# Two mixes reorganised in a two-block transformer layer: where a weight is split, which engine gates, how often a Fourier mix is folded, and when its tables and keys are loaded

### What does this kernel compute?

```python
def first_block(x, ...):
    z = rmsnorm(x, norm_pre_g) @ w_in                  # q, k, v, gates, convolution parts
    for window, dilation in ((128, 1), (512, 4), (2048, 16)):
        o_i, lse_i = dilated_window_attn(q, k, v, window, dilation)
    mix_w = softmax(stack(lses), axis=0)               # shares of the three patterns
    attn_out = sum(mix_w * outs) * silu(g_attn)
    y = concatenate([attn_out, conv_out]) @ w_out
    return x + rmsnorm(y, norm_post_g)

def fourier_mix(u, w_f, b_f):                          # 8 groups of 64 channels
    mixed = fft2(ug, axes=(tokens, channels of the group), norm="ortho").real
    return einsum('bsgc,gcd->bsgd', mixed, w_f) + b_f

def second_block(x, ...):
    u_f, q, k, v = split(modulated_norm(x) @ w_in_2)
    y = concatenate([fourier_mix(u_f), windowed_gqa(q, k, v, rel_bias, sink)]) @ w_out_2
    x = x + g1 * y
    return x + g2 * expert_choice_moe(modulated_norm(x))
```

### Which lines change?

- w_out is no longer loaded whole and split at the start of MixOut. Eight blocks of 128 rows are loaded, copied on ScalarE and subtracted on VectorE at even distances during Attend. Its parts and the dilated tiles get other memory for that.
- MixOut: the gate goes from GpSimd to VectorE; the residual is added in two halves of 512 columns; the turn of tile t + 1 stands between the two halves of the product of tile t; the work of ScalarE and VectorE on a tile is reordered.
- Fourier: folded tokens are parted into even and odd ones, and the outputs into quarters, so that each product runs over four blocks of 128 tokens and 512 outputs instead of eight and 1024. The quarters are put together on VectorE, partly from SBUF.
- Tables of Fourier are loaded during MixIn; keys, values, bias and the first queries of Attend2 are loaded during Fourier. Attend2 and Residual2 get their tiles from shared memory, with the same arithmetic.

```diff
-        self.dilated = {n: pair(f"at_by{PATTERNS[n][1]}") for n in range(1, NP3)}
+
+        by, raw = (tile[:, :, :].rearrange("p a b -> p (a b)") for tile in wide.tiles)
+        self.dilated = {n: tuple(by[:, i * S:(i + 1) * S] for i in (2 * n - 2, 2 * n - 1)) for n in range(1, NP3)}
+        self.raws = [raw[:, i * D:(i + 1) * D] for i in range(2)]
...
+    def w_block(self, j):
+
+        every = self.duos // (ND + 1)
+        return j // every - 1 if j % every == 0 and 1 <= j // every <= ND else None
...
+            k = self.w_block(j)
+            if k is not None:
+                w.wait_ge(self.wo_in[k % 2], k // 2 + 1)
+                w.e.activation(self.w_out.hi[:, k, :], self.raws[k % 2], ACT.Copy).then_inc(self.wo_hi.h, 1)
...
+            k = self.w_block(j - 1)
+            if k is not None:
+                w.wait_ge(self.wo_hi, k + 1)
+                w.e.tensor_tensor(self.w_out.lo[:, k, :], self.raws[k % 2], self.w_out.hi[:, k, :].bitcast(F32),
+                                  ALU.subtract).then_inc(self.wo_lo.h, 1)
...
-            if j == self.per // 2:
-                self.wide.sp_load(w, self.core.io["w_out"], self.wide_in)
+            k = self.w_block(j + 4)
+            if k is not None:
+                w.wait_ge(self.wo_lo, k - 1)
+                w.e.dma_start(self.raws[k % 2], self.core.io["w_out"][k * P:(k + 1) * P, :]).then_inc(self.wo_in[k % 2].h, 16)
...
     def pe(self, w):
         self.pe_turn(w, 0)
         for t in range(NT):
+            self.pe_output(w, t, 0)
             if t + 1 < NT:
                 self.pe_turn(w, t + 1)
-            self.pe_output(w, t)
+            self.pe_output(w, t, 1)
...
     def act(self, w):
         w.e.dma_start(self.g_post[:, :], self.core.io["norm_post_g"].partition_broadcast(P)).then_inc(self.g_in.h, 16)
-        for i in range(ND // 4):
-            self.wide.act_split(w, self.w, D, i, self.wide_in, self.w_hi)
         self.act_shares(w, 0)
-        for i in range(ND // 4, ND // 2):
-            self.wide.act_split(w, self.w, D, i, self.wide_in, self.w_hi)
+        self.act_conv(w, 0)
+        self.act_shares(w, 1)
         self.act_turn(w, 0)
-        self.act_shares(w, 1)
-        self.act_shares(w, 2)
         for t in range(NT):
             if t + 1 < NT:
+                self.act_conv(w, t + 1)
+            if t + 2 < NT:
+                self.act_shares(w, t + 2)
+            self.act_square(w, t, 0)
+            if t + 1 < NT:
                 self.act_turn(w, t + 1)
-            if t + 3 < NT:
-                self.act_shares(w, t + 3)
-            self.act_output(w, t)
+            self.act_square(w, t, 1)
...
     def dve(self, w):
+        self.dve_least(w, 0)
         self.dve_shares(w, 0)
         self.dve_combine(w, 0)
-        for i in range(ND // 4, ND // 2):
-            self.wide.split_lo(w, self.w, D, i, self.w_hi, self.w_lo["dve"])
+        self.dve_conv(w, 0)
+        self.dve_least(w, 1)
         self.dve_turn(w, 0)
         self.dve_shares(w, 1)
         self.dve_combine(w, 1)
-        self.dve_shares(w, 2)
         w.wait_ge(self.g_in, 1)
-        for t in range(NT):
+        for t in range(NT + 1):
+            if t + 1 < NT:
+                self.dve_conv(w, t + 1)
+            if t + 2 < NT:
+                self.dve_least(w, t + 2)
+            if t >= 1:
+                self.dve_output(w, t - 1)
             if t + 1 < NT:
                 self.dve_turn(w, t + 1)
             if t + 2 < NT:
+                self.dve_shares(w, t + 2)
                 self.dve_combine(w, t + 2)
-            if t + 3 < NT:
-                self.dve_shares(w, t + 3)
-            self.dve_output(w, t)
-
-    def dve_shares(self, w, t):
+
...
+        w.wait_ge(self.a_turned, 2 * (t - 1))
+        e.tensor_tensor(self.attns[t % 2][:, :], part[0][:, :], self.gate_in[t % 2][:, :], ALU.mult).then_inc(self.gated.h, 1)
...
-        self.pool_gate(w, 0)
-        self.pool_gate(w, 1)
         for t in range(NT):
-            if t + 2 < NT:
-                self.pool_gate(w, t + 2)
             self.pool_output(w, t)
-
...
-        w.wait_ge(self.y1_out, 2 * t + 2)
         w.wait_ge(self.x_st[t % 2], t // 2)
         w.wait_ge(self.x_in[t % 2], t // 2 + 1)
-        w.e.tensor_tensor(self.xo[t % 2][:, :], self.y1[:, :], self.mx[t % 2][:, :], ALU.add).then_inc(self.x_out.h, 1)
+        for h in range(2):
+            cols = slice(h * BANK, (h + 1) * BANK)
+            w.wait_ge(self.y1_out, 2 * t + h + 1)
+            w.e.tensor_tensor(self.xo[t % 2][:, cols], self.y1[:, cols], self.mx[t % 2][:, cols], ALU.add).then_inc(self.x_out.h, 1)
 
...
+                self.tables.dve_clear(w, self.w_lo, ND // 2)
...
+                if t == 3:
+                    self.tables.sp_load(w)
...
+    def sp_load(self, w):
...
+        for i in range(4):
+            w.e.dma_start(self.dft[i], io["t_dft"][i].rearrange("(t p) k -> p t k", p=P)).then_inc(done.h, 16)
...
+    def pool_load(self, w):
+        self.pool_q(w, 0, self.q01_in)
+        w.e.dma_start(self.kz[0], self.core.s_kT2[:, 0:HD, :]).then_inc(self.k_in.h, 16)
+        for to in range(2):
+            w.e.dma_start(self.kz[1][to * HD:(to + 1) * HD, :], self.core.s_kT2[1 - to, HD:2 * HD, :]).then_inc(self.k_in.h, 16)
+        self.pool_q(w, 1, self.q01_in)
...
+    def sp_load(self, w, rows_st):
+        w.e.dma_start(self.v, self.core.s_v2.rearrange("(t p) c -> p t c", p=P)).then_inc(self.v_in.h, 16)
+        skew = bass.AP(self.core.s_bias.tensor, P - 1, [[4 * P - 1, P], [P * 4 * P, NH2], [1, SPAN]])
+        w.wait_ge(rows_st, 1)
+        w.e.dma_start(self.bias, skew).then_inc(self.bias_in.h, 16)
...
     def pe_transform(self, w, c):
+
         te, to = self.tok[c % 2]
+        t, NB = self.t, self.NB
         w.wait_ge(self.act_out, self.act_at["fold", c])
...
+        for name, tile, first, table in (("D", to, NB, 3), ("B", te, NB, 1), ("C", to, 0, 2), ("A", te, 0, 0)):
+            bank = self.pe_bank(w, name, c)
+            if name == "A":
+                w.e.matmul(bank[:, :], self.mid[0:1, c % 2, :], t.alt, start=True, stop=False)
+            for n in range(NB):
+                end = w.e.matmul(bank[:, :], tile[:, first + n, :], t.dft[table][:, n, :],
+                                 start=n == 0 and name != "A", stop=n == NB - 1)
+            end.then_inc(self.prod[name].h, 1)
+            if name == "D":
+
+                bank = self.pe_bank(w, "half", c)
+                for n in range(NB):
+                    w.e.matmul(bank[:, 1:2], to[:, NB + n, :], t.altc, start=n == 0, stop=n == NB - 1)
+                for n in range(NB):
+                    w.e.matmul(bank[:, 0:1], te[:, n, :], t.altc, start=n == 0, stop=False)
+                w.e.matmul(bank[:, 0:1], self.mid[0:1, c % 2, :], t.alt[0:1, 0:1], start=False, stop=True).then_inc(self.half_prod.h, 1)
...
+    def act_second(self, w, c):
+        b, d = self.b, self.d
+        w.wait_ge(self.dve_out, self.dve_at.get(c - 1, 0))
+        w.wait_ge(self.prod["D"], c + 1)
+        w.e.activation(d[:, 0:BANK], self.banks[self.use["D", c] % 8][:, :], ACT.Copy).then_inc(self.act_out.h, 1)
+        w.wait_ge(self.half_prod, c + 1)
+        w.e.activation(d[:, BANK:], self.banks[self.use["half", c] % 8][:, 1:2], ACT.Copy).then_inc(self.act_out.h, 1)
+        w.wait_ge(self.prod["B"], c + 1)
+        w.e.activation(b[:, :], self.banks[self.use["B", c] % 8][:, :], ACT.Copy).then_inc(self.act_out.h, 1)
...
     def dve_fold(self, w, c):
         e, u, (ev, od) = w.e, self.us[c % 2], self.eo
         w.wait_ge(self.u_in[c % 2], c // 2 + 1)
-        w.wait_ge(self.tok_prod, c * (2 * self.NH_T // 4 + 1) - 1)
-        e.tensor_tensor(ev[:, 1:], u[:, 1:HALF], u[:, S - 1:HALF:-1], ALU.add)
-        e.tensor_tensor(od[:, 1:], u[:, 1:HALF], u[:, S - 1:HALF:-1], ALU.subtract)
-        e.tensor_copy(ev[:, 0:1], u[:, 0:1])
-        e.memset(od[:, 0:1], 0.0).then_inc(self.folded.h, 1)
+        w.wait_ge(self.tok_prod, c * 5 - 1)
+        for tile, op in ((ev, ALU.add), (od, ALU.subtract)):
+            e.tensor_tensor(tile[:, 0, 1:], u[:, 2:HALF:2], u[:, S - 2:HALF:-2], op)
+            e.tensor_tensor(tile[:, 1, :], u[:, 1:HALF:2], u[:, S - 1:HALF:-2], op)
+        e.tensor_copy(ev[:, 0, 0:1], u[:, 0:1]).then_inc(self.folded.h, 1)
 
     def dve_transform(self, w, c):
...
+        out, bias = self.mixT[:, c, :], self.t.bias[:, c:c + 1]
+        b, d, ab, cd = self.b, self.d, self.ab, self.cd
+        bank = lambda name: self.banks[self.use[name, c] % 8]
+        e, done = w.e, self.dve_out
+        w.wait_ge(self.rows_st, 1)
+        w.wait_ge(self.act_out, self.act_at["half", c])
+        w.wait_ge(self.prod["C"], c + 1)
+        e.tensor_tensor(cd[:, :], bank("C")[:, :], d[:, 0:BANK], ALU.add).then_inc(self.summed.h, 1)
+        e.tensor_tensor(d[:, 0:BANK], bank("C")[:, :], d[:, 0:BANK], ALU.subtract).then_inc(done.h, 1)
+        w.wait_ge(self.act_out, self.act_at["B", c])
+        w.wait_ge(self.prod["A"], c + 1)
```

(126 more changed lines are left out.)

301 lines of the change are left out of this document (117 added, 184 removed).

### What did one profiled run look like?

The page is one execution under the profiler, slowest core; times in us unless marked ns, Lnnn a source line. Parts: engine busy times, 40 slices in busy tenths (PEclk is TensorE's granted clock), DMA queues, the critical chain, the costliest instruction groups (busy, mean ns, idle before and its releaser), DMA issues. The chain is left out here.

```text
span 3782.1 us, 55906 instructions
## 1 busy us (share of the span) xinstructions
PE 3373.8 (89%) x21710; PEld 2815.8 (74%) x21711; DVE 1826.5 (48%) x4080; ACT 1324.7 (35%) x2919; POOL 1065.6 (28%) x1096
## 2 busy tenths in 40 slices
PE   6999999898999788699775998982999999999998
PEld 5777777676777566599542666771999999999997
DVE  3331233215888788422111993227555555555553
ACT  4111411115888611344200552221343343343342
POOL 3246423532213133344101432430211211212221
PEclk9999999999999899899887898985999999999999
DMA  5324332435543366232514442223666666666663
GB/s 161 91 90 141 124 89 81 134 95 158 161 137 97 104 243 203 75 98 80 173 24 73 88 70 101 101 93 105 201 204 208 219 203 204 220 201 207 216 207 105
DMA packets 467117, 528.20 MB, mean 140 GB/s; under 512 B 35108, under 2 KB 392324, under 8 KB 464806
## 3 DMA queue, kind: packets, MB, share of 16 engines
q1 hardware_dynamic: 422438, 462.48, 38.1%
q0 software_dynamic: 38288, 60.83, 7.5%
q10 hardware_dynamic: 6128, 1.32, 0.2%
HBM read 418.02 MB, written 106.52 MB: 139 GB/s over the span
## 5 line engine op out<-in xcount | busy, mean ns | idle before, releaser
L172 PE MATMUL bank<-w_hi,hT_hi 128*128 128x512 f32 x768 | 314.0, 409 | 0.3 <-POOL hT_lo L646 0.3
L173 PE MATMUL bank<-w_lo,hT_hi 128*128 128x512 f32 x768 | 306.0, 398 | 0.0
L174 PE MATMUL bank<-w_hi,hT_lo 128*128 128x512 f32 x768 | 305.9, 398 | 0.0
L1001 ACT ACTIVATE probs<-scores,rows 128x256 f32<-128x256 f32 (+1 forms) x576 | 258.7, 451 | 69.8 <-DVE rows L1037 66.9
L2615 ACT ACTIVATE e_sil<-bank 128x256 f32<-128x256 f32 x128 | 49.0, 383 | 493.1 <-PE bank L174 493.1
L1037 DVE CUSTOM_DVE_ANT_0 scores<-bank,band 128x256 f32<-128x256 f32 (+1 forms) x576 | 177.1, 363 | 63.9 <-PE bank L944 60.5
L2835 POOL DMA_INDIRECT out<-e_y,idx x32 | 51.0, 1593 | 472.5 <-DVE e_y L2800 467.7
L2662 DVE TENSOR_TENSOR e_hid<-e_sil,bank 128x256 f32<-128x256 f32 x128 | 53.4, 417 | 266.4 <-ACT e_sil L2615 266.4
L172 PEld LDWEIGHTS bank<-w_hi,hT_hi 128*128 128x128 f32 x768 | 147.0, 191 | 38.2 <-issue 7.2
L2813 POOL CAST e_hh<-e_hid 128x256 fp32r<-128x256 f32 x128 | 53.5, 418 | 422.4 <-DVE e_hid L2662 422.3
L174 PEld LDWEIGHTS bank<-w_hi,hT_lo 128*128 128x128 f32 x768 | 146.5, 191 | 34.7
(11 more groups left out here) (348 smaller groups left out, 10581.0 us busy)
## 6 DMA issues: line engine op xcount, KB each, us to landing
e_raw<-in_w_gate SPq DMA_DIRECT2D x64, 1024.0 KB, 5.2
e_raw<-in_w_up SPq DMA_DIRECT2D x64, 1024.0 KB, 5.9
e_raw<-in_w_down SPq DMA_DIRECT2D x64, 1024.0 KB, 5.3
w_raw<-in_w_in SPq DMA_DIRECT2D x48, 512.0 KB, 4.3
w_ada<-in_w_ada SPq DMA_DIRECT2D x48, 512.0 KB
s_o<-rows SPq DMA_DIRECT2D x288, 66.0 KB, 1.9
o_in<-s_o SPq DMA_DIRECT2D x48, 396.0 KB, 4.4
s_qkT<-qkT SPq DMA_DIRECT2D x48, 256.0 KB, 2.3
```

The source lines that it names most:

```text
L172: pe.matmul(out, left.hi, right.hi, start=start, stop=False)
L173: pe.matmul(out, left.hi, right.lo, start=False, stop=False)
L174: return pe.matmul(out, left.lo, right.hi, start=False, stop=stop)
L1001: end = w.e.activation(pr[:, h, lo:], sc[:, h, lo:], ACT.Exp, bias=row[:, P + h:P + h + 1], scale=-1.0, accum_out=row[:, P + 2 + h:P + 3 + h])
```

### How fast was the old version?

| what | before |
|---|---|
| median of 3 runs | 3787.59 us (3785.51 to 3791.78) |
| the profiled execution, its own time | 3783.89 us |
| its span in the trace | 3782.1 us |
| granted TensorE clock, mean over the span | 0.948 |
| busy: TensorE, its weight loads | 3373.8 us (89%), 2815.8 us (74%) |
| busy: VectorE, ScalarE, GpSimd | 1826.5 us (48%), 1324.7 us (35%), 1065.6 us (28%) |

### Did it help?

The edit saved 2.4% of the run time.

The changed kernel takes 3695.86 us (median of 4 runs, 3693.24 to 3702.53) beside 3789.06 us of the kernel before on the same chip: 93.2 us less, a ratio of 0.9757 with a 95% interval of 0.974 to 0.9774. The prediction had the direction, and 58 us too much of it (151 us). The profiled execution took 3693.24 us, its span is 3691.4 us.

The account below looks back on a forecast made before the run. TensorE was taken to bound the kernel almost everywhere (busy 3373.8 of 3782.1 us). Savings of 130 (Fourier) + 10 (between tiles) + 17 (output start) - 6 (attention delay) = 151 took 3787.6 to 3636 us, range 3602 to 3672.

Parts of the forecast that it names:

- the smaller loads about 17: Fourier, TensorE's 19.4 us wait for a fold whose input arrives late: smaller loads save about 17 us.
- its 130: End of projection to first windowed score: halved runs, middle row, early tables, smaller loads and early keys save about 130 us.
- Halved runs, keys, middle row: Fourier: second fold saves 16 x 3.55 = 57 us, middle row 4, early keys 45 less a 4 us tail, 41.
- Start of the output stage: First mix's output: w_out split leaves the chain, second turn no longer precedes the first product; saves 17 us.
- Between the tiles: First mix's output: 10 of 19 us of waits saved, VectorE with the gate nearly tied at 11.5 to 13 us.
- Attention: Eight more copies and subtractions, about 1 and 1.5 us each, delay a busy TensorE by 6 us.
- Tables in the projection (MixIn) "have room": Projection: loading the Fourier tables there has room, DMA share being 0.29; no cost was counted.
- The way to slower: Expert stage granted clock 0.85 instead of 0.98 after a denser middle: costs 180 us, near 3815 us; slower 0.02.

Follow-up runs that it names:

- the first block's part: Kernel before plus only w_out split beside the attention, gate on VectorE, residual in halves, turn between product halves; Fourier and windowed attention unchanged: 3760.78 against 3786.28 us.

### Why was the prediction wrong?

The forecast was 3636 us (3602 to 3672), the time 3696. The direction held, and so did the largest terms; one term of the Fourier stage failed, and the terms between the tiles, in the attention and in MixIn were mis-sized.

**Main cause.** The kernel got 93 us faster, about 68 us of it from the Fourier mix and its loads and 25.5 us from the first block (measured by making only the first block's part: 3760.8 against 3786.3 us). In the Fourier stretch, from the end of MixIn to the first windowed score, 243.6 us became 167.9: the second fold halves each run of matmuls (7.13 to 3.60 us, sixteen of them), the keys no longer keep TensorE waiting (45.1 us before), and the wait at the stage's start is 9.5 instead of 17.0 us. It did not get faster still because TensorE waited 40.0 us for the third block of channels, where it had waited 19.4. The input block stood in SyncE's queue behind the 2 MB store of the position bias rows, behind a wait for that store and behind the load of the bias that follows the wait, and the store took 52 us. With the last two blocks issued ahead of the wait and the bias load the kernel took 3675.8 us (3675.3 with the stored row in a place of its own, where the wait was 23.1); with all four issued ahead of the store 3658.1 us, and the wait was 6.9 us.

**The step that failed** was "the smaller loads about 17": with the 8 MB of tables gone from the stage, the wait for the third block was to fall from 19.4 to 2.4 us. It was 40.0. Two things were left out.

The first is what else stood ahead of the block. The bias load with its wait for the store is new on the queue of the third and fourth block, and the whole diff shows this order; what it does not show is that the store takes 45 us even when the second attention loads nothing beside it (kernel of 3711.8 us, keys loaded late). The 38 us too much divide by the runs: 17 went when the two blocks were issued ahead of the wait and the bias load (40.0 to 23.1), 8 more when the early loads were away, too (15.1), and 8 more, with the early loads there again, when the blocks were issued ahead of the store itself (6.9). The last 4.5 us are VectorE's, which makes the quarters' outputs before the next fold.

The second is that this term and the halved runs are not independent. In the kernel before, TensorE was through with the work ahead of the third block 48.5 us after the store was issued (1849.5 to 1898.1), and the block was used after 65.5 us (1915.0). With the tables gone and the store alone ahead of the block it was used after 47.0 us (1827.2 to 1874.2), but the halved runs had TensorE through after 34.5 us (1861.7). With runs of the old length it would have found the block nearly ready, and the 17 us would have come. This is worked out from the two traces; no run had the old runs with the tables away. Work that is saved ahead of a transfer turns into waiting when the transfer does not land sooner.

This one wait is off by 38 us of the 54 by which the Fourier stretch missed its 130. The rest: 4.3 us more ahead of the fourth block (6.9 after 2.6), 2.5 us at the start of the stage, some 3 us in two small waits, and some 6 us of work, since TensorE lost 54.6 and not 61 us. Most of that is the clock: the multiplications with the channel matrices, as many as before, took 25.3 instead of 20.7 us. Behind the 40 us of idle time the granted clock was 0.50 (the level of 1.2 GHz) from 1900.7 to 1904.2, and sixteen matmuls took 3.78 us; from 1841.1 to 1842.9, at 1.00 (2.4 GHz), sixteen took 1.95.

**Halved runs, keys, middle row:** right, but for the link with the wait told above. A run of matmuls took 3.60 us instead of 7.13; the wait of 45.1 us for the keys became a tail of outputs of 5.3 us (forecast 4); the middle row's products of 1.12 us halved in number.

**Start of the output stage:** right. 17 us were forecast from the last turn of the attention to the first product, and 43.0 became 25.9, so 17.1. The wait ahead of the first turn is 19.6 us instead of 26.2, and the 10.6 us ahead of the second turn no longer stand before the product.

**Between the tiles:** mis-sized. I counted 10 of the 19 us of waits, since VectorE was to be nearly tied with TensorE (11.5 to 13 us a tile) with the gate, moved there from GpSimd, on it. The stretch got 20.9 us shorter, from 212.8 to 191.9. (The forecast's 48 products at 0.23 us a tile are 11.0 us and not 11.2, which changes nothing.) VectorE had about 10.4 us of work a tile (166 us over the sixteen), because two of its operations, over which GpSimd's work ran before, went from 1726 to 418 and from 1388 to 171 ns, more than the gate's 0.96 us added. The Trainium skill (SBUF — State Buffer, Who interferes with whom) says that a VectorE instruction with two SBUF inputs contends with a GpSimd instruction that reads SBUF; the two operations are of that kind, and the trace agrees with these numbers. No run moved the gate alone, and VectorE's work was reordered with it, so that GpSimd made them long is read from the overlap in the timeline and not shown by a run. The prediction named GpSimd as a rival and did not read what it cost.

**Attention:** mis-sized by 3 us. 6 us of delay were forecast, 413.0 became 422.0 us. TensorE's waits for VectorE's copies of outputs (`oT`) went from 1.3 to 9.6 us. The subtraction of a block of w_out was put at 1.5 us; it took 2.3 us on average over eight. The first of them, in the timelines of VectorE and of GpSimd of the changed kernel, took 3.05 us, the first 2.0 of them while GpSimd copied.

```profile
939.44 3.05 DVE L1042 TENSOR_TENSOR w_out_lo<-wide_more,w_out_hi 128x1024 fp32r<-128x1024 f32 x1
```

```profile
937.37 4.03 POOL L1105 COPY wide<-at_k 128x2048 f32<-128x2048 f32 x1
```

**Tables in the projection (MixIn) "have room":** wrong by 6.4 us. The mean DMA share of 0.29 hid that four tables of 1 MB come in one burst on the queue of the stage's own stores: ScalarE waited 9.3 us for a store behind them, and TensorE then 3.9 us for ScalarE. With the tables MixIn took 272.0 us, with the first block's part of the change alone 265.6.

**The way to slower,** a lower clock in the experts: did not happen. They took 1170.4 us instead of 1165.9, and the whole span had a granted clock of 0.949 instead of 0.948.

The errors add up: +54 in the Fourier stretch, -11 between the tiles, +3 in the attention, +7 in MixIn, and +7 in stretches whose code is unchanged give the 60 us between 3636 and 3696.

### What carries over to other kernels?

When a wait on a DMA is about to shrink, list everything that stands ahead of that transfer on its queue, waits included, and take each one's own landing time; a new load with a semaphore wait in front of it holds up every later load of that queue. Then ask when the consumer gets there: work saved ahead of a transfer is not saved if the transfer lands no sooner. Issue what TensorE needs next ahead of big stores that it does not need, which made the change worth 126 instead of 93 us here, for two free pieces of memory. And before moving work off GpSimd, compare the time of each VectorE operation with that of the same shape elsewhere: 1.7 us for 256 elements, where the same shape takes 0.4 elsewhere, says how much it may get back.

### What was not expected of the hardware?

- A store of 2 MB from 8 partitions took 45 us with little beside it (49 GB/s, busy share 0.47) and 51 to 57 us beside the early loads; a load of 1 MB issued behind it on the same queue was used 36 to 46 us after its issue, where both ends can be seen 5.5 us after the store landed. With four such loads issued ahead of it, TensorE waited no longer than 6.9 us for any of them.
- Early loads are not free even in a stage with a mean DMA share of 0.29: 4 MB of tables cost MixIn 6.4 us, by way of a small store that stood behind them on the queue.
